# Query and key weights asked for at the start, with no wait for the second x tile

## The diff under test

GpSimd no longer waits for x tile 1 before it asks for the query and key weights. Everything behind that point in its program (the four parts of the weights, x tiles 4 to 9, and so on) follows at once. Nothing else differs.

```diff
         dma(out=self.PACK[:], in_=self.pack_d).then_inc(self.d_pack, 16)
         dma(out=self.WGU[:], in_=self.a_wgu).then_inc(self.d_wgu, 16)
-        gp.wait_ge(self.d_x[1], 16)
         for c in range(4):
             dma(out=self.WQK[:, 2 * c:2 * c + 2, :], in_=rows(c, 0, 1024)).then_inc(self.d_wqk[c], 16)
             if c % 2 == 1:
```

## The computation

```
h = _rmsnorm(x, a_norm)
q, k, v, r, gl = jnp.split(h @ w_in, SPLITS_A, axis=-1)      # 512 | 512 | 1024 | 1024 | 16 columns
log_a = jax.nn.log_sigmoid(gl @ w_gate_up + b_gate) / 16
... chunked state update with k, v and the decay; out = gated(state, q, r) @ w_out
x = x + mixer(h);  x = x + _conv_ffn(_rmsnorm(x, f_norm))     # for both layers
return _rmsnorm(x, final_norm)
```

## The kernel as it stood

| | |
|---|---|
| time, median of 3 runs | 1444.42 us (1444.4 to 1444.95) |
| the profiled execution's own time | 1448.86 us |
| its span, slowest core (core 0) | 1447.5 us |
| spans of the eight cores | 1441.1 to 1447.5 us |
| TensorE matmul busy | 1411.2 us (97%) |
| VectorE, ScalarE, GpSimd busy | 57%, 42%, 9% |
| share of TensorE in the chain that ended last | 94% |
| share of "DMA X<-x" in it | 1% |

### Profiler output for the unedited kernel

One profiled execution on the slowest core, in us unless ns is written; L12 is line 12 of the kernel. 1 busy time (PEld: TensorE's weight loads), 2 busy tenths in 40 slices (PEclk: granted clock), 3 DMA queues, 4 the chain that ended last, 5 costly groups with the idle time before them and its releaser, 6 DMA issues.

```text
span 1447.5 us, 19222 instructions; the slowest of 8 cores (1441.1 to 1447.5 us)
## 1 busy us (share of the span) xinstructions
PE 1411.2 (97%) x6557; PEld 638.1 (44%) x6690; DVE 822.2 (57%) x1041; ACT 606.3 (42%) x1017; POOL 130.8 (9%) x224
## 2 busy tenths in 40 slices
PE   8998999999999999999999999999999999999998
PEld 3433444444444444444444444444444444444443
DVE  5755565655553455445585555675554355545567
ACT  6645675545420443044454333345441044204454
POOL 5211111210100010001000001000100001000100
PEclk9999999999999999999999999999999999999999
DMA  9965235535330321232265333266113112311214
GB/s 230 185 150 102 45 74 76 95 71 87 59 59 1 45 51 25 35 44 51 27 105 88 44 44 59 37 102 110 32 27 59 21 25 51 59 17 28 51 55 178
DMA packets 136705, 97.89 MB, mean 68 GB/s; under 512 B 83089, under 2 KB 120225, under 8 KB 136610
## 3 DMA queue, kind: packets, MB, share of 16 engines
q0 software_dynamic: 50768, 57.76, 24.1%
q1 hardware_dynamic: 85840, 38.90, 12.9%
q10 hardware_dynamic: 2, 0.00, 0.0%
HBM read 117.69 MB, written 8.39 MB: 87 GB/s over the span
## 4 chain that ended last, share of the span: by engine, by line
PE 94%; ACT 2%; issue 1%; DMA 1%; DVE 1%; SPq 0%; DVEq 0%; ACTq 0%
PE PS L856 42%; PE PS L879 21%; PE PS L900 11%; PE PS L732 6%; PE PS L913 4%; PE PS L778 3%; PE PS L627 3%; DMA X<-x 1%; PE PS L760 1%; PE PS L636 1%; PE PS L617 1%; PE PS L770 1%; DVE gl_s L1312 0%; ACT gl_sb L1043 0%; PE PS L623 0%
## 5 line engine op out<-in xcount | busy, mean ns | idle before, releaser
L856 PE MATMUL PS<-xn,wring 128*128 128x512 bf16 x2758 | 606.0, 379 | 3.1
L856 PEld LDWEIGHTS PS<-xn,wring 128*128 128x128 bf16 x2816 | 275.5, 98 | 332.3 <-issue 0.3
L879 PE MATMUL PS<-wring,hh 128*128 128x512 bf16 x1380 | 303.4, 379 | 1.5
L1215 DVE TENSOR_TENSOR X<-X,PS 128x512 f32<-128x512 f32 x256 | 173.6, 685 | 139.1 <-PE PS L879 116.7
L1148 ACT ACTIVATE ffn_ga<-PS,vecs_sb 128x1024 f32<-128x1024 f32 x88 | 97.9, 1112 | 272.4 <-PE PS L856 272.2
L879 PEld LDWEIGHTS PS<-wring,hh 128*128 128x128 bf16 x1408 | 137.8, 98 | 166.1
L1157 ACT ACTIVATE ffn_ga<-ffn_ga 128x1024 f32<-128x1024 f32 x88 | 92.9, 1056 | 248.4 <-DVE ffn_ga L1456 248.4
L1460 DVE TENSOR_TENSOR hh<-ffn_ga,PS 128x1024 bf16<-128x1024 f32 x88 | 107.5, 1221 | 117.9 <-ACT ffn_ga L1157 117.9
L900 PE MATMUL PS<-xn,wring 128*128 128x512 bf16 x753 | 165.1, 379 | 0.8
L1453 DVE SCALAR_TENSOR_TENSOR ffn_ga<-ffn_ga,vecs_sb 128x1024 f32<-128x1024 f32 x88 | 113.0, 1285 | 76.0 <-ACT ffn_ga L1155 71.4
L1456 DVE SCALAR_TENSOR_TENSOR ffn_ga<-ffn_ga,vecs_sb 128x1024 f32<-128x1024 f32 x88 | 113.1, 1285 | 11.0 <-DVE ffn_ga L1453 2.3
(11 more groups left out here) (102 smaller groups left out, 868.5 us busy)
## 6 DMA issues: line engine op xcount, KB each, us to landing
wring<-f_w_up POOLq DMA_DIRECT2D x14, 1024.0 KB, 12.5
wring<-f_w_down POOLq DMA_DIRECT2D x44, 256.0 KB, 7.5
X<-x SPq DMA_DIRECT2D x16, 512.0 KB, 5.5
out<-X SPq DMA_DIRECT2D x16, 512.0 KB, 2.6
wring<-f_w_up POOLq DMA_DIRECT2D x8, 768.0 KB, 9.7
wring<-b_w_in POOLq DMA_DIRECT2D x12, 512.0 KB, 8.8
wring<-a_w_in POOLq DMA_DIRECT2D x8, 512.0 KB, 27.5
X<-x POOLq DMA_DIRECT2D x8, 512.0 KB, 20.8
```

The lines of the kernel that those rows point to most:

```text
L856: ins = mm(self.PS[:, b0 + t, :], w[:, kc, jb * 128:(jb + 1) * 128], self.XN[:, kc, c:c + 512], start=(kc == 0), stop=(kc == KC - 1))
L879: ins = mm(self.PS[:, PB[k % 8], :], self.H[:, c, i * 128:(i + 1) * 128], self.row(("d", layer, t, c))[:, n * 512:(n + 1) * 512], start=(c ...
L1215: self.nc.vector.tensor_tensor(xs, xs, self.PS[:, b, :], ALU.add).then_inc(self.v_add, 1)
```

## Forecast, written ahead of the run

It took transfers of x tiles 0 to 3 to bound each core's start; 2.7 us delay less 1.18 and 0.65 left 0.9, rounded to 1.1 us: 1445.5 us, range 1442.5 to 1449.0, no change that counts.

## Timing with the edit

About level: a run takes 0.26% more time than it did.

The changed kernel took 1448.69 us (median of 9 executions, eight of them between 1447.9 and 1450.7), the kernel before 1444.86 us beside it on the same chip. The ratio is 1.0026, with a 95% interval of [1.0017, 1.0035]: slower by 3.8 us. The two profiled executions hide this, since the one of before took 1448.86 us and the one of after 1448.69 us. Core 0 of before waited 9.47 us for a reload of x at 117 us, where cores 1 and 7 waited 5.77 and 6.60 us, so the medians over the eight cores are the better witnesses: the median span went from 1442.2 to 1445.4 us.

The account below looks back on a forecast made before the run.

Parts of the forecast that it names:

- Earlier weights bring nothing: At the kernel's start, the 47 query and key matmuls (10.60 us) never waited for weights, so earlier weights shorten nothing.
- Tile 3 is late by 2.7 us: At the start, weights flowing from about 4.3 us land x tile 3 at 14.7 us, not 12; gate 2.7 us later.
- Equal shares: At the start, the weights' queue q0 and x tiles' queue q1 are served alike, landing tile 3 at 14.7 us.
- the way to a slower time: Longer gaps between the four transposes lower TensorE's clock, the gate's 1.89 us double, nothing is absorbed: 1449.0 us; slower 0.30.
- ScalarE's slack absorbs 1.8 us: After the gate's start, ScalarE's waits for x4 (1.18 us) and x7 (0.65 us) vanish into the delay, leaving 0.9 us.

## Afterwards

### Why the prediction was right on the delay and wrong on what becomes of it

The main cause of the measured 3.8 us: without the wait, the packets of the query and key weights share the DMA engines with x tiles 2 and 3, whose last packet then ends at 14.1 us and not at 11.6 us (medians of eight cores). That is some 2.6 us of the loss. The last packet of the tiles follows the start of the weights in three kernels: weights from 8.2 us, tiles done at 14.1 us (the change); from 10.4 us, 11.6 us (before); from 13.9 us, 11.5 us (GpSimd's wait put on tile 3). The rest, 1.3 to 1.5 us, is TensorE's clock, which falls while it waits for the late tiles. Together they move the first query matmul on TensorE from 19.07 to 23.0 us, and TensorE, which leads from there to the end, makes little of it up.

- **Earlier weights bring nothing: right, and for more than one reason.** The prediction argued that the query and key matmuls never waited for weights, since 47 of them took 10.60 us. They took 10.53 us for 48 after, and on no core of the kernel before does one of them wait for weights. Moreover the weights were in no sooner: their first two parts ended at 19.2 us in both kernels. They were asked for 5.45 us earlier on core 0 (2.75 and 8.20 us), but their first packet started only 2.2 us earlier (8.2 and 10.4 us, medians), and until the x tiles were done they shared the engines with them.

- **Tile 3 is late by 2.7 us: right in size, with a wrong input and some luck.** The prediction let the weights flow from 4.3 us and so put tile 3's landing at 14.7 us where it took 12 us. The last packet of the four tiles ended 2.5 us later (11.6 to 14.1 us) and the gate projection began 2.6 us later (17.16 to 19.8 us). But the weights began at 8.2 us. Equal shares held roughly: from 10 to 12 us the two queues of core 1 took 50.7% and 47.6%, over the whole shared stretch on all cores 60 to 62% and 41 to 45%. By the prediction's own rule, an estimate: from 8.2 us the tiles needed 2.2 us alone and 1.2 us at half share, so 2.8 us alone, and at half share throughout they would have ended at 13.8 us. They ended at 14.1 us, because they got less than half; two errors of opposite sign brought the 14.7 us near. The Trainium skill's page "DMA: Bandwidth & Descriptors", section "Queues, rings and completion order", says that an engine goes round the queues that have work, packet by packet; the shares are near what such turns would give, and no run here shows the turns themselves.

- **The clock: named as the way to a slower time, and it happened.** The prediction kept it out of the likeliest case. In the changed kernel TensorE idles 2.59 us on core 0 for tile 3's scaling, where it idled 0.52 us, and runs the gate at the lower level. Core 0, stretches (PEclk is the third number from the right), before and then after:

```profile
16.00:19.00 3.00, 2.29 (x17) 0.98 (x14) 0.50 (x2) 0.65 (x2) 3.00 (x6) 1.00 1.06 197
```

```profile
16.00:19.00 3.00, 1.38 (x11) 0.69 (x12) 1.48 (x3) 1.99 (x3) 0.00 (x0) 0.88 1.06 234
19.00:22.00 3.00, 3.00 (x9) 0.83 (x8) 0.00 (x0) 0.00 (x0) 0.00 (x0) 0.55 0.99 262
```

  The granted clock is 1.00 in the kernel before, and 0.88 and then 0.55 after, so most of the second stretch ran at 1.2 GHz and not at 2.4 GHz. The gate's eight matmuls took 3.24 us and not 1.89 us (medians): 1.35 us, where the prediction had put 1.9 us. The kernel before shows the same on one core: on core 4 TensorE idled 2.20 us between two transposes, the clock was 0.52 from 16 to 19 us, and the gate took 3.04 us. Two runs priced this at the end. With more matmuls on the mask (dummy matmuls whose result nobody reads) in the gap, the changed kernel's gate was back at 1.89 us on all cores and the time fell from 1448.5 to 1447.2 us (medians; single executions of the two overlap). With those matmuls taken out of the kernel before, which left the transfers alone, the gate took 3.54 us and the time rose from 1444.64 to 1446.16 us. The page "TensorE: Matmul & The Clock Gate" of the Trainium skill, section "What's actually happening", gives the two levels and ties them to how busy TensorE has been lately; the runs agree as far as they go.

- **ScalarE's slack absorbs 1.8 us: wrong, and this is the step that failed.** The prediction took ScalarE's waits on core 0 for x tiles 4 (1.18 us) and 7 (0.65 us) off the delay, 2.7 to 0.9 us. The waits vanished as it said, yet on core 0 they lay beside the path. What held tile 7 there in the kernel before was TensorE. Core 0 before, timeline:

```profile
34.10 1.64 PE L611 MATMUL PS<-gl_pack,xtm 128*128 128x128 bf16 x24
35.27 0.69 DVE L1260 COPY xn<-PS 128x1024 bf16<-128x1024 bf16 x1 [0.28 <-PE PS L611]
35.87 1.28 DVE L1246 SCALAR_TENSOR_TENSOR xtm<-X,ffn_ga,gamma 128x1024 bf16<-128x1024 f32 x1
37.30 0.61 PE L611 MATMUL PS<-gl_pack,xtm 128*128 128x128 bf16 x8 [1.56 <-DVE xtm L1246]
```

  VectorE scales tile 7 behind its copy of tile 5, which waits for TensorE's transpose of tile 5, which stands behind the query and key matmuls. So a later first query matmul moves all of it. Core 0 after:

```profile
38.03 0.69 DVE L1259 COPY xn<-PS 128x1024 bf16<-128x1024 bf16 x1 [0.84 <-PE PS L610]
38.63 1.28 DVE L1245 SCALAR_TENSOR_TENSOR xtm<-X,ffn_ga,gamma 128x1024 bf16<-128x1024 f32 x1
40.06 0.61 PE L610 MATMUL PS<-gl_pack,xtm 128*128 128x128 bf16 x8 [1.69 <-DVE xtm L1245]
```

  On core 0 the query matmuls began 2.83 us later and the second segment's gate (that of tiles 4 to 7) 2.77 us later (39.58 to 42.35 us). Over the cores 3.9 us at the first query matmul became 3.4 us at the second gate and 3.1 us at the third (57.35 to 60.48 us): 0.8 us absorbed and not 1.8 us.

  The first 0.5 us of that comes from the wait for x4 after all, on cores that the prediction had not read. On five of the eight (1, 2, 3, 5 and 6) ScalarE waited longer for x4 before the change, 1.6 to 2.1 us, so its activations for the gate came late, and key matmuls waited for them. Core 5 before, timeline:

```profile
22.11 1.06 ACT L962 ACTIVATE gl_sr<-X 128x1024 bf16<-128x1024 f32 x1 [2.14 <-DMA X<-x]
23.17 2.40 ACT L1005 ACTIVATE ffn_ga<-PS,ffn_ga 128x512 f32<-128x512 f32 x4
...
25.14 8.36 PE L636 MATMUL PS<-xn,wring 128*128 128x512 bf16 x38 [0.20 <-ACT ffn_ga L1005]
```

  From the first query matmul to the second gate these five cores took 20.8 to 21.4 us before and the other three 20.4 us; after the change all took 20.4 to 20.6 us. So a wait for x4 absorbed delay only by what it had beyond some 1.1 us: 0.4 to 1.0 us on five cores, and nothing on core 0.

The sum that the runs give: the late tile 2.6 us (the changed kernel with the clock mended, 1447.2 us, less 1444.64 us) and the low clock 1.3 to 1.5 us, against 3.8 us measured. Both terms are read against the same 1447.2 us, so that they add up proves little; what stands by itself is the 1.5 us that the slow gate cost with the transfers of before. The forecast of 1445.5 us had the first term right, cut it by an absorption that was mostly not there, and left the second to its way to a slower time. That way ended at 1449.0 us, close to the measured 1448.69 us, and slower had been given a chance of 0.30.

One theory formed after the result fell: that the tiles were held up in the kernel before as well, and would gain from more room. With GpSimd's wait put on tile 3, tile 3 came no earlier (12.2 us), the weights' first packet started at 13.9 us, and the kernel took 1449.94 us against 1444.64 us. The wait on tile 1 releases the request while the last tiles are on their way, and the request's own delay of some 2 us covers the rest.

What stays open: why a request made 5.45 us earlier had its first packet only 2.2 us earlier. The small constants stand ahead of it in the same queue, and their last packets end at 9.3 us in the changed kernel, but no run took them away.

### What to carry to other kernels

When a transfer that nobody waits for is asked for sooner, ask whose bytes it will sit beside: here the tiles' queue on one core fell from 97.8% of the engines (8 to 10 us, before) to 47.6% (10 to 12 us, after), and the tile that the first matmuls need paid. Before an engine's idle time is counted as slack that absorbs a delay, follow the chain past it: only a wait on the chain absorbs, and here the chain ran through TensorE and VectorE while ScalarE waited beside it. Read the chain on every core: one core's wait was free where another's was not. A delay that leaves TensorE idle between short bursts can cost a second time in the clock of the matmuls behind it (here gaps of 1.7 to 2.9 us before the last transpose, 1.3 to 1.5 us at the end); cheap matmuls in the gap gave that part back.

### What the runs showed of the hardware

A request on GpSimd's queue that was made 5.45 us earlier had its first packet only 2.2 us earlier (8.2 and 10.4 us), and its 512th packet at the same time (19.2 us). A request held back until tile 3 had landed (12.93 us on core 1) cost more than one made too early: 5.3 us against 3.8 us, and the squares of x4, which lies behind the weights, started at 25.72 us (21.16 us before).
